# Convolution taps put off by half a block more, attention slots moved behind the last projection, and a quarter of the experts' down weights cast in DRAM ahead of time

### Which function is being tuned?

```python
xn = rms_norm(x, g);  proj = xn @ w_in                    # 2048 tokens x 2048, w_in 2048 x 7424
u = a * sigmoid(b)                                         # a, b: 1024 channels each
u = depthwise_conv(u, width 31) + b;  y_conv = silu(layer_norm(u)) @ w_conv_out
q, k, v = rms_norm(q), rms_norm(k), v                      # 16 query heads, 2 KV heads, head size 64
y_attn = sliding_window_attention(q, k, v, window 128, bias, sinks) @ w_attn_out
h = x + (sigmoid(g0) * y_conv + sigmoid(g1) * y_attn) @ w_mix_out
h = h + memory_cross_attention(rms_norm(h), rms_norm(mem)) # 256 memory rows, 4 heads
xs = rms_norm(h); choose 1 of 4 groups, then 2 of its 8 experts for each token
for each expert e of 32:                                   # rows grouped by expert
    ys = (silu(xs @ w_g[e]) * (xs @ w_u[e])) @ w_dn[e]     # w_gu 2048 x 1024, w_dn 512 x 2048, f32
y = h + sum over the token's 2 experts of gate * ys
```

### What does the change do?

`conv_order` now puts the taps of block c-2 (before: c-1) between the projections of block c, in its first half (before: in its second). The slots run at 228 for 128 projection steps, so that 41 of 269 are left behind the last projection, beside the taps of blocks 6 and 7. The down weights are split by columns: `w_dnA`, the first quarter, is cast into `wdnB` in DRAM as a fifth `precast` for each expert (1 MB read, 0.5 MB written; the other four 2 MB and 1 MB each), and `load_dn` gathers the two parts with a DMA each. The casts become 160 (before 128), by stage about 45, 65 and 50 (before 37, 45 and 46). In the gate stage the phase table is made ahead of the clearing of semaphores.

```diff
@@ -20,6 +20,7 @@
 CONV_CH = 1024
 CW = 31
 NSH = 9
+HDN = D
 NQH = 16
 NKV = 2
 HD = 64
@@ -41,7 +42,7 @@
 MAGIC = 12582912.0
 NEGM = -30000.0
 HGU = KC * DE
-N_CASTS = 4 * NE
+N_CASTS = 5 * NE
 RING = 5
 CH_V, CH_K, CH_Q, CH_CONV, CH_C, CH_M, N_CH = 0, 1, 2, 10, 26, 74, 82
 M_PE_HEAD = 2
@@ -127,7 +128,8 @@
         I['w_xq'] = self.din('w_xq', [128, KC * XW])
         I['w_xo'] = self.din('w_xo', [128, XH * D])
         I['w_gu'] = self.din('w_gu', [NE * 128, KC * 2 * DE])
-        I['w_dn'] = self.din('w_dn', [NE * 128, FC * D])
+        I['w_dnA'] = self.din('w_dnA', [NE * 128, HDN])
+        I['w_dnB'] = self.din('w_dnB', [NE * 128, FC * D - HDN])
         I['w_rt'] = self.din('w_rt', [128, KC * 36])
         I['pcol'] = self.din('pcol', [128, PCOL_N])
         I['prow'] = self.din('prow', [128, PROW_N])
@@ -137,6 +139,7 @@
         self.I = I
         self.y = nc.dram_tensor("y", [T, D], F32, kind="ExternalOutput").ap()
         self.wguB = [self.dscratch("wguB%d" % s, [NE * 128, HGU], BF16) for s in range(2)]
+        self.wdnB = self.dscratch("wdnB", [NE * 128, HDN], BF16)
         self.hnS = self.dscratch("hnS", [T, D], BF16)
         self.ysS = self.dscratch("ysS", [2 * T, D], BF16)
         self.mergedS = self.dscratch("mergedS", [NT, 128, KC * 128], BF16)
@@ -244,11 +247,16 @@
         for _ in range(n):
             if self.n_precast >= N_CASTS:
                 return
-            ex, m = divmod(self.n_precast, 4)
+            ex, m = divmod(self.n_precast, 5)
             self.n_precast += 1
-            r0, s = ex * 128 + 64 * (m % 2), m // 2
-            pool.dma_start(out=self.wguB[s][r0:r0 + 64, :].rearrange("a (b c) -> a b c", c=2048),
-                           in_=I['w_gu'][r0:r0 + 64, s * HGU:(s + 1) * HGU].rearrange("a (b c) -> a b c", c=2048)).then_inc(self.s_wB[ex // 8], 16)
+            if m < 4:
+                r0, s = ex * 128 + 64 * (m % 2), m // 2
+                pool.dma_start(out=self.wguB[s][r0:r0 + 64, :].rearrange("a (b c) -> a b c", c=2048),
+                               in_=I['w_gu'][r0:r0 + 64, s * HGU:(s + 1) * HGU].rearrange("a (b c) -> a b c", c=2048)).then_inc(self.s_wB[ex // 8], 16)
+            else:
+                r0, dst, src = ex * 128, self.wdnB, I['w_dnA']
+                pool.dma_start(out=dst[r0:r0 + 128, :].rearrange("a (b c) -> (a b) c", c=2048),
+                               in_=src[r0:r0 + 128, :].rearrange("a (b c) -> (a b) c", c=2048)).then_inc(self.s_wB[ex // 8], 16)
 
     def stage_front(self, es):
         pe, act, dve, pool, sp, I = self.pe, self.act, self.dve, self.pool, self.sp, self.I
@@ -566,27 +574,29 @@
 
     def conv_order(self):
 
-        steps = []
-        for c in range(8):
-            steps += [('proj', c, n, s) for n in range(2) for s in range(4)]
-            for k, (n, s) in enumerate(((2, 0), (2, 2), (3, 0), (3, 2))):
-                steps += [('taps', c - 1, k, 0)] if c > 0 else []
-                steps += [('proj', c, n, s), ('proj', c, n, s + 1)]
         out, a = [], 0
-        for g, x in enumerate(steps):
-            out.append(x)
-            while a < (g + 1) * 8 // 5:
+
+        def slots(to):
+
+            nonlocal a
+            while a < to:
                 out.append(('slot', a, 0, 0))
                 a += 1
-        for k in range(4):
-            end = (16 * NT + 13) - 3 * (4 - k)
-            while a < end:
-                out.append(('slot', a, 0, 0))
-                a += 1
-            out.append(('taps', 7, k, 0))
-        while a < 16 * NT + 13:
-            out.append(('slot', a, 0, 0))
-            a += 1
+        for c in range(8):
+            for n in range(4):
+                for s in range(0, 4, 2):
+                    if c >= 2 and n < 2:
+                        out.append(('taps', c - 2, 2 * n + s // 2, 0))
+                    for h in range(2):
+                        out.append(('proj', c, n, s + h))
+                        slots((16 * c + 4 * n + s + h + 1) * 228 // 128)
+        for c in (6, 7):
+            if c == 7:
+                slots(a + 6)
+            for k in range(4):
+                out.append(('taps', c, k, 0))
+                slots(a + 3)
+        slots(16 * NT + 13)
         return out
 
     def stage_attn_conv(self):
@@ -920,7 +930,7 @@
                 if what == 'taps':
                     pool_sum(g, n)
                     continue
-                if g % 7 == 3 and g < 256:
+                if g % 5 == 3 and g < 224:
                     self.precast(1)
                 if g > 0 and g % 8 == 0 and g <= 16 * NT:
                     pool_diag((g - 8) // 16, (g // 8 - 1) % 2)
@@ -1028,7 +1038,7 @@
             pool_centre(0)
             for j in range(KC):
                 if j > 0:
-                    self.precast(3)
+                    self.precast(4 if j % 3 else 5)
                 for n in range(4):
                     i = 4 * j + n
                     if i < 3:
@@ -1173,9 +1183,9 @@
             dve.scalar_tensor_tensor(out=s0[nb][:], in0=s0[nb][:], scalar=1.0, in1=psYc[nb][:], op0=ALU.add, op1=ALU.mult).then_inc(gated, 1)
 
         def dve_prog():
-            self.retire(*self.finished)
             for q in range(4):
                 dve.tensor_scalar(out=phase[:, q, :], in0=self.ones_f[:], scalar1=self.pc('quarter', q), scalar2=None, op0=ALU.mult).then_inc(phased, 1)
+            self.retire(*self.finished)
             for n in range(4):
                 dve_var(n)
             dve_scale(0)
@@ -1350,7 +1360,7 @@
             pool.dma_start(out=wxq[:].rearrange("p k c -> p (k c)"), in_=I['w_xq']).then_inc(wxq_loaded, 16)
             pool.dma_start(out=wxo[:].rearrange("p k c -> p (k c)"), in_=I['w_xo']).then_inc(wxo_loaded, 16)
             for i in range(NT):
-                self.precast((3 if i < 11 else 2) if i < NT - 2 else N_CASTS, m_full, done('o', i, 0))
+                self.precast(3 if i < NT - 2 else N_CASTS, m_full, done('o', i, 0))
                 if i == NT - 2:
                     pool.wait_ge(m_full, done('mix', NT - 1, 3))
                     pool.wait_ge(self.s_wB[0], 8 * 16 * (N_CASTS // NE))
@@ -2019,7 +2029,10 @@
 
         def load_dn(i):
             s = i % NSL
-            pool.indirect_dma_start(out=wdn[:, s * LDN:(s + 1) * LDN], out_offset=None, in_=I['w_dn'][:, :],
+            pool.indirect_dma_start(out=wdn[:, s * LDN + HDN:(s + 1) * LDN], out_offset=None, in_=I['w_dnB'][:, :],
+                                    in_offset=bass.IndirectOffsetOnAxis(ap=widx[:, i:i + 1], axis=0),
+                                    bounds_check=w_last, oob_is_err=False).then_inc(wdn_loaded[s], 16)
+            pool.indirect_dma_start(out=wdn[:, s * LDN:s * LDN + HDN], out_offset=None, in_=self.wdnB[:, :],
                                     in_offset=bass.IndirectOffsetOnAxis(ap=widx[:, i:i + 1], axis=0),
                                     bounds_check=w_last, oob_is_err=False).then_inc(wdn_loaded[s], 16)
 
@@ -2041,7 +2054,8 @@
                 pool.wait_ge(self.s_h2_stored[b], 16 * len(range(b, NT, NH)))
             for b in range(2):
                 pool.wait_ge(self.s_hn_stored[b], 16 * NT // 2)
-            pool.dma_start(out=wdn[:, 0:LDN], in_=I['w_dn'][0:128, :]).then_inc(wdn_loaded[0], 16)
+            pool.dma_start(out=wdn[:, 0:HDN], in_=self.wdnB[0:128, :]).then_inc(wdn_loaded[0], 16)
+            pool.dma_start(out=wdn[:, HDN:LDN], in_=I['w_dnB'][0:128, :]).then_inc(wdn_loaded[0], 16)
             pool.memset(xe[0][:], 0.0).then_inc(prep, 1)
             pool.memset(xe[1][:], 0.0).then_inc(prep, 1)
             pool.wait_ge(prep, 2)
@@ -2118,7 +2132,7 @@
         def pe_down(i):
             reg, off = slot_offset(i, 1)
             pe.wait_ge(actT_done, i + 1)
-            pe.wait_ge(wdn_loaded[i % NSL], 16 * (i // NSL + 1))
+            pe.wait_ge(wdn_loaded[i % NSL], 32 * (i // NSL + 1))
             for cg in range(4):
                 n = 4 * i + cg
                 if n >= 3:
@@ -2380,12 +2394,12 @@
         ring[CH_C + 3 * j + 2] = kmaj(np.concatenate([inp['w_conv_out'][0][:, js], ao[:, js]], axis=0))
     w_rt = kmaj(np.concatenate([inp['w_router_group'][0], inp['w_router_expert'][0]], axis=1))
     w_mix = inp['w_mix_out'][0]
-    w_dn = np.ascontiguousarray(inp['w_expert_down'][0].reshape(NE, FC, 128, D).transpose(0, 2, 1, 3)).reshape(NE * 128, FC * D)
+    w_dn = inp['w_expert_down'][0].reshape(NE, FC, 128, D).transpose(0, 2, 1, 3).reshape(NE * 128, FC * D)
     shared = {
         'w_ring': ring, 'w_mix_out': np.stack([kmaj(w_mix[:, g * 512:(g + 1) * 512]) for g in range(4)]),
         'w_xq': kmaj(inp['w_xq'][0]), 'w_xo': kmaj(inp['w_xo'][0]),
         'w_gu': np.ascontiguousarray(inp['w_expert_gu'][0].reshape(NE, KC, 128, 2 * DE).transpose(0, 2, 1, 3)).reshape(NE * 128, KC * 2 * DE),
-        'w_dn': w_dn,
+        'w_dnA': np.ascontiguousarray(w_dn[:, :HDN]), 'w_dnB': np.ascontiguousarray(w_dn[:, HDN:]),
         'w_rt': w_rt, 'w_taps': taps, 'pcol': pcol, 'prow': prow, 'biasQ': biasQ, 'cst': cst,
```

### What does the profiler show before the change?

The page is one execution under the profiler, slowest core; times in us unless marked ns, Lnnn a source line. Parts: engine busy times, 40 slices in busy tenths (PEclk is TensorE's granted clock), DMA queues, the critical chain, the costliest instruction groups (busy, mean ns, idle before and its releaser), DMA issues.

```text
span 3306.1 us, 43277 instructions; the slowest of 8 cores (3205.9 to 3306.1 us)
## 1 busy us (share of the span) xinstructions
PE 2613.3 (79%) x14110; PEld 1280.4 (39%) x14110; DVE 1188.4 (36%) x1799; ACT 848.4 (26%) x1731; POOL 730.2 (22%) x752
## 2 busy tenths in 40 slices
PE   6988797866999999985887889548899866987710
PEld 4533333322444444443444445324444433443300
DVE  3435565545211111121444455542333322322217
ACT  5734444434111111111433333301111111111100
POOL 0012233226311111110000000123343322333200
PEclk9999999978999999998998999769999988998855
DMA  9857877763889888889899998459999999999999
GB/s 239 128 74 107 130 110 105 118 109 113 122 124 142 127 127 127 126 143 210 156 142 190 148 166 168 140 147 237 260 247 248 266 258 242 241 280 249 269 296 325
DMA packets 132350, 591.48 MB, mean 179 GB/s; under 512 B 34096, under 2 KB 71088, under 8 KB 98480
## 3 DMA queue, kind: packets, MB, share of 16 engines
q0 software_dynamic: 72912, 455.49, 73.4%
q1 hardware_dynamic: 59232, 133.23, 13.2%
HBM read 1030.85 MB, written 225.97 MB: 380 GB/s over the span
## 4 chain that ended last, share of the span: by engine, by line
PE 52%; DMA 27%; DVE 8%; issue 4%; another core or an unknown queue 3%; ACT 2%; SPq 2%; POOL 1%; DVEq 0%; ACTq 0%; POOLq 0%
PE p_psG L1090 13%; DMA s_wdn<-w_dn,s_widx 10%; DMA s_wgu<-wguB,s_widx 5%; PE p_psY L2128 5%; PE p_PM L1406 4%; DMA s_U<-s_u 4%; PE p_psGt L2113 4%; PE p_psUp L2113 4%; PE p_psQ L435 3%; PE p_psYc L1098 3%; PE p_psYa L1093 3%; DMA s_yyH<-ysS 3%; DMA s_hD<-x 2%; SPq L937 2%
## 5 line engine op out<-in xcount | busy, mean ns | idle before, releaser
L1090 PE MATMUL p_psG<-s_xnT,s_wr 128*128 128x512 bf16 x2048 | 454.4, 380 | 0.0
L2113 PE MATMUL p_psGt<-s_wgu,s_XeT 128*128 x1008 | 396.2, 393 | 64.5 <-DMA s_wgu<-wguB,s_widx 59.5
L2113 PE MATMUL p_psUp<-s_wgu,s_XeT 128*128 x1008 | 395.9, 393 | 0.0
L2128 PE MATMUL p_psY<-s_wdn,s_actT 128*128 x1008 | 256.6, 413 | 113.4 <-DMA s_wdn<-w_dn,s_widx 113.0
L1090 PEld LDWEIGHTS p_psG<-s_xnT,s_wr 128*128 128x128 bf16 x2048 | 201.1, 98 | 244.4 <-issue 4.7
L1406 PE MATMUL p_PM<-s_wmix,s_mgt 128*128 128x512 bf16 x1024 | 242.3, 393 | 11.4 <-DMA s_mgt<-mergedS 7.9
L2196 DVE TENSOR_TENSOR s_hact<-p_psUp,s_sg 128x512 bf16<-128x512 f32 x63 | 43.6, 692 | 544.6 <-ACT s_sg L2171 544.6
L250 POOL DMA_DIRECT2D wguB<-w_gu x128 | 66.1, 520 | 686.6 <-PE p_PM L1492 455.3
L1171 DVE SCALAR_TENSOR_TENSOR s_s<-s_s,p_psYa 128x512 f32<-128x512 f32 x64 | 44.0, 687 | 481.2 <-PE p_psYa L1093 480.3
L2128 PEld LDWEIGHTS p_psY<-s_wdn,s_actT 128*128 128x128 bf16 x1008 | 103.6, 105 | 241.1 <-issue 153.5
L2016 POOL DMA_INDIRECT s_wgu<-wguB,s_widx x124 | 124.8, 1007 | 310.2 <-PE p_psUp L2113 285.5
(11 more groups left out here) (298 smaller groups left out, 3854.3 us busy)
## 6 DMA issues: line engine op xcount, KB each, us to landing
wguB<-w_gu POOLq DMA_DIRECT2D x128, 1024.0 KB, 18.3
s_wr<-w_ring POOLq DMA_DIRECT2D x77, 512.0 KB, 10.4
s_xtA<-x SPq DMA_DIRECT2D x16, 1024.0 KB, 16.3
s_hD<-x SPq DMA_DIRECT2D x16, 1024.0 KB, 32.6
h2S<-s_hD SPq DMA_DIRECT2D x16, 1024.0 KB, 22.2
s_yyH<-ysS POOLq DMA_DIRECT2D x16, 1024.0 KB, 25.9
s_htH<-h2S SPq DMA_DIRECT2D x12, 1024.0 KB, 21.3
y<-s_htH SPq DMA_DIRECT2D x12, 1024.0 KB, 10.7
```

What stands on the lines that cost most here:

```text
L1090: m = pe.matmul(ps[:], w[kind][:, kc, :], xnT[:, kc, ns], start=(kc == 0), stop=(kc == KC - 1))
L2113: m = pe.matmul(ps[:], XeT[i % 2][:, kc, :], wgu8[:, bass.ds(off + 2 * (kc * 2 * DE + o), 2 * DE)].bitcast(BF16), start=(kc == 0), stop=(k ...
L2128: m = pe.matmul(psY[n % 3][:], actT[i % 2][:, fc, :], wdn8[:, bass.ds(off + 2 * (fc * D + cg * 512), 1024)].bitcast(BF16), start=(fc == 0) ...
```

### How fast was the old version?

| | |
|---|---|
| time, median of 3 runs | 3286.96 us (3280.83 to 3464.99) |
| profiled execution, its own time | 3307.32 us |
| span of its slowest core (core 1) | 3306.1 us; the eight 3205.9 to 3306.1 us |
| TensorE busy; mean granted clock, core 1 | 2613.3 us (79%); 0.904 |
| HBM read, written | 1030.85 MB, 225.97 MB |
| 900 to 1100 us (gate stage): TensorE busy, granted clock, DMA share | 200.00 of 200 us, 1.00, 0.93 |
| 2600 to 2900 us (expert stage): the same | 237.18 of 300 us, 0.90, 0.98 |
| chain: first expert gather released at; last store of `ysS` | 2226.55 us; 3175.59 us |

### What did the forecast say?

Attention and convolution were taken as bound by TensorE waits, the gate stage by TensorE at full clock, the experts by weight waits. Terms -48 + 20 - 38 = -66 us gave 3221 us, 3160 to 3275 in eight cases of ten.

### What happened to the run time?

Run time went up by 3.0%.

The changed kernel takes 3380.05 us (median of 4 runs, 3365.72 to 3403.05) against 3284.46 us of the kernel before: the ratio is 1.030, with a 95% interval of 1.023 to 1.037. It is about 96 us slower, where 66 us less were forecast. Ratios compare fast runs only: in some executions the cores of one die show a lower granted clock and the time is some per cent longer (one run of the kernel before took 3464.99 us).

The account below looks back on a forecast made before the run.

Parts of the forecast that it names:

- The gate stage: +20 us: Gate stage: 108 us more DMA time against some 60 us free, part hidden, the rest in the ring wait; +20 us.
- 60 us said to be free: Gate stage: DMA time taken as free beside a software queue busy 84.1% of 620 us; some 60 us.
- such shares usually stretch: Gate stage: part of the DMA excess hides behind five ring slots, and such hidden shares usually grow; no separate size.
- Attention and convolution: -48 us: Up to about 755 us: regrouping wait -58, later attention slots +15, early phase table -5; sum -48 us.
- the wait for the regrouping DMA: Attention and convolution: taps wait 58.4 us for regrouping of `U`; nearly all should go, counted as -58 us.
- the 5 us forecast: Before the gate stage: phase table built ahead of the semaphore clears gives back some 5 of 7.0 us.
- the 15 us forecast: After the last projection: 41 attention slots instead of 20, waiting for `diag_a`; 15 us more.
- The expert stage: -38 us: Expert stage, 2226 to 3180 us: loads fall from 8 MB read to 7.5; -45 us if reads set pace, -38 taken.
- The slower side: Whole kernel: slower by over 2%, chance 0.06.
- the strongest way to a slower kernel: Gate stage pays all 108 us, experts win nothing, attention tail eats half its gain: 3370 us.

### Why was the prediction wrong?

**The main cause.** The change has each core read 33.6 MB and write 16.8 MB more in DRAM to cast a quarter of the down weights ahead of time, in stages whose DMA engines were already busy for 0.72 to 0.85 of the time in the mean, and for 0.82 to 0.99 in the part that paid most. With the whole change in place and these 32 casts not issued the kernel took 3309.54 us; with them (the gate stage's casts only issued more evenly) 3409.84 us on the same chip. That is 100 us, 57 of them in the gate stage and the stretch behind it. Casts and split weights without the new order made the kernel 4.5% slower; the new order without them made it 0.8% faster.

**"The gate stage: +20 us" failed.** This is the term that was mis-sized. The forecast counted 108 us of DMA time for 13.5 MB more, and then assumed that most would vanish: in 60 us said to be free, behind the five ring slots, and because "such shares usually stretch". The stage went from 699 to 794 us and the stretch behind it from 64 to 90: 121 us, 9.0 us per MB, more than the whole 108. The 60 us were no measured room. The DMA share was 0.82 to 0.99 in the hundreds of us before, and the busy time behind such a share moves by itself: the same 71.3 MB took the software queue 491, 510 and 579 us in three runs that cast the same 45 MB in a gate stage of 699 us; after the change 83.6 MB took 683 us. When the share reached 1.00 to 1.01, the rate stayed at 124 to 137 GB/s, the transfers that the stage needs landed later (ring chunks 8.6 to 18.6 us, stores of the merged branches 35.4 to 138.5), and TensorE waited, 59.4 us of it for ring chunks; with it the granted clock fell from 1.00 to between 0.91 and 0.97. Nor did the order of issue matter: with the casts one or two at a time the stage took 789 us. Nor is the next stage better: 20 casts moved to the mixing stage gave back 120 us and cost 195 there.

**"Attention and convolution: -48 us" failed as well: this stretch became 23 us longer (742 to 765).** Three things went into that.

First, the wait for the regrouping DMA did go to nothing, and the phase table gave the 5 us forecast (7.0 to 2.0). But 58.4 us was the value of the slowest core; the eight cores had 21.3 to 58.4, 36.7 in the mean. And the tail behind the last projection cost more than the 15 us forecast. With the new order alone the last projection started 53 us earlier than with the old order on the same chip (695 to 642), but the tail grew from 51 to 82 us, some 11 of these 31 being work of TensorE that had moved there (34.1 to 45.4 us on one core of each order). That left 23 us of gain.

Second, the wait moved: the taps now meet the regrouping of the next block on SyncE's queue, and the fourth eviction waits for the store of the first `cv` buffer. With the casts of before this wait of ScalarE was 0.4 to 15.6 us on the eight cores, with those of the change 45.6 to 57.8; the wait of the projections until `psA` is read rose from about 30 us to about 40 with the new order and to 63 to 84 with the whole change. So the last projection came no earlier than before the change (689 and 688 us), while the longer tail stayed. A fourth `cv` buffer wasn't tried, so how much of that would come back is open.

Third, the casts of this stage weren't in the sum. There are 8 more of them, 3 MB, and they are issued closer together. In the old order they put the start of the gate stage from 747 to 825 us on one chip. The 3 MB aren't the whole reason: with the down casts not issued, so with 2 MB fewer than before, the wait for the store was still 27.9 to 38.4 us and the gate stage started at 752 us, against 724 with the new order and the old casts on another chip. Whether the closer spacing does the rest is open. It leaves the DMA engines at a share of 0.35 in the last 100 us ahead of the gate stage (0.64 before), room that the change left unused.

**"The expert stage: -38 us" held in its direction and, alone, in its size.** The split gather alone brought 37 us there (969 to 932 on one chip), the whole change 22 (955 to 933).

What limits the full DMA engines stays open. The Trainium skill, "HBM Reference", section "Specifications (TRN2)", gives about 358 GB/s as one core's share of HBM when both cores of a pair stream. By an estimate from the issues, this case's gate stage moved some 211 MB to and from HBM in 699 us before (142 for 45 casts at 3.15 MB read and written, 50 for 48 chunks, 19 for other loads and stores), about 300 GB/s, and 253 MB in 794 us after, about 320: in order of size the trace agrees with a core near that share, but no run here tells this limit from one of the DMA engines.

**The slower side was drawn, and priced too lightly.** The forecast named, as the strongest way to a slower kernel, the gate stage paying its whole 108 us, at 3370 us; 3380 was measured. The nearness of the two is partly luck: that way also let the expert stage win nothing and the attention stage win 25 us, where the first won 22 and the second lost 23. Slower by over 2% got 6 chances in 100, though the forecast's own sum had 108 us of work against 60 us of room.

**Not forecast and not settled:** the mixing stage became 20 us shorter with the same volume, 40 MB before and 39.5 now. Its first 11 steps now cast 2.7 MB each in place of 3.0, and the last ones more, where the DMA share was 0.74 and then 0.48. That is some 3 MB moved away from full engines, 27 us at 9 us per MB, so the right order of size. With the down casts not issued the stage wrote 35 MB and took 633 us, against 664 with 39.5 MB on the same chip. No run isolates the place of the casts.

### What carries over to other kernels?

Converting weights ahead of time moves bytes before it saves any. Here one MB read by a gather that casts became one MB read, half a MB written and half a MB read again, for weights that are gathered about once: 100 us paid for 22 to 37. It should pay if the converted copy is read several times, or in a stretch whose DMA engines have real room, which no run here tried; the last 100 us ahead of the gate stage, with a share of 0.35, would be the first place to try. A mean share of about 0.9 left no room that could be counted on, and the added work should be booked at its full price.

When a consumer is put off so that its transfer can land, look at what else that queue issues at the new moment, and how many output buffers the consumer has: a wait that disappears for one reader may come back as a full buffer on another engine. And read a wait that you want to remove on all cores: the slowest one had 58.4 us of it, the mean 36.7.

### What was not expected of the hardware?

- At a full DMA share the written rate depends on the kind of transfer: 124 to 137 GB/s in the gate stage, with casts from DRAM to DRAM, and 261 GB/s in the expert stage of the same execution, with gathers into SBUF.
- The price of one more MB cast stayed near the same value in two very different stages: 9.0 us in the gate stage, 10.8 in the mixing stage (195 us for 18 MB). In the gate stage the price begins right above the 45 MB of before: with 40.5 MB it takes the same 699 us, TensorE's own time, and from 45 to 52 MB it and the stretch behind it already take 72 us more, on two chips.
- Stores on another queue were delayed most: the 1 MB stores of the merged branches, issued from SyncE, landed four times as late (35.4 to 138.5 us) when the software queue was full. GpSimd, which issues the ring chunks in order behind its own work, stood 166.5 us for them. How much of TensorE's 59.4 us for ring chunks comes by this way, and how much from the chunks' own later landing, no run separates.
- The profile's HBM line counts gathers that don't happen. It shows 33.0 MB less read with the split gather (1030.85 to 997.82), which is 63 times 0.524 MB, all 63 positions. But the whole expert stage moved 244 MB, and 63 loads of 6.29 MB would be 396.
